# Expert stage of a decoder layer: second products and stacking placed ahead of the next tile's first products

## The chip, the cores and the metric

One core of one Trainium2 chip runs the whole layer in one launch. The metric is the device time in microseconds (us) of a launch. Before the change it was 2235.27 us, the median of 3 runs (2229.84 to 2235.81). The change touches only the last stage, the experts.

## The reference, cut to what matters

The layer takes 256 prompt tokens and 8 x 8 sample tokens, so 320 tokens of width 2048 in float32. After attention (h below) comes a mixture of experts: 4 groups of 8 experts, hidden width 256, and each token uses 2 of the 32 experts.

```python
hg = jnp.einsum('nd,edf->nef', ut, w_gate_e)
hu = jnp.einsum('nd,edf->nef', ut, w_up_e)
hid = (jax.nn.silu(hg) * hu * combine[..., None])
out = jnp.einsum('nef,efd->nd', hid, w_down_e)
y = h + out
```

The kernel computes an expert only for the tokens that chose it, yet it must read every expert's weights: 2048 x 512 numbers for gate and up (4.19 MB) and 256 x 2048 for down (2.10 MB), 6.29 MB for each of 32 experts.

## The kernel before, in words

**Tiles.** Tokens are sorted by expert into tiles of 32 slots (`TW`). There are 52 tiles (`NTILE`): one "base" tile for each of the 32 experts, and 20 "more" tiles for experts with over 32 tokens. `ORDER` is the fixed order in which they are worked on: base 0, 1, 2, 3, more 0, base 4, more 1, base 5, base 6, more 2, base 7, more 3, base 8, and so on. A more tile stands directly ahead of each of the bases 4, 5, 7, 8, 9, 11, 12, 13, 14, 16, 17, 18, 20, 21, 22, 24, 25, 26, 27 and 29. The bases 6, 10, 15, 19, 23, 28, 30 and 31 follow the base before them directly. A more tile that no token needs still runs through all engines; its weights and tokens are addressed past the end of the table and aren't fetched.

**Steps of a tile.** TensorE's program (`@block.tensor`) has four:
- `turn(n)`: transposes 128 gathered tokens (4 tiles) in four groups of four (L2168); VectorE (`keep`, L2270) scales each group into the array `u`.
- `first(i)`: the gate and up products of tile i, 32 matmuls of a tile in the trace (L2191). The 16 slices of the contraction come in four quarters; each quarter has its own load of 1 MB.
- `middle(i)`: ScalarE has copied the four partial sums out of the bank (L2245), and TensorE stacks and adds them (L2202). ScalarE then takes SiLU (L2249), VectorE multiplies (L2284).
- `second(i)`: the down products (L2219); VectorE copies the result (L2291), GpSimd's queue stores it (L2131).

**The order by hand.** Pass i of TensorE's loop issues `first(i)`, due `turn`s, `middle(i-1)`, `second(i-2)`. VectorE's loop has its own order to match. Nothing reorders at run time: an engine that waits holds up all that stands behind it in its program.

**The loads.** Gate-and-up weights have two buffers, down weights two; base n uses the buffer of base n-2 (expert 2 has buffers of its own, which the more tiles take over). SyncE's queue issues them in this fixed order, n = 3 to 33:

```python
for c in range(4):
    if c < 3: sp.wait_ge(gu_free, 3 * earlier(n) + c + 1)
    else:     sp.wait_ge(gu_done, AT["base", earlier(n)] + 1)
    load_gu(sp, e, a, n, c)
if n >= THIRD + 3:
    sp.wait_ge(dn_done, AT["base", earlier(n - 2)] + 1)
    load_dn(sp, e, a, n - 2)
```

So the queue carries gate-up of n (4 x 1 MB, L1890), then down of n-2 (2 MB, L1895), then gate-up of n+1. A quarter of gate-up n can be issued when `first` of base n-2 has used that quarter; `earlier(n)` is n-2 from n = 5 on. `second` of a base waits for its down weights on `e.dn_in` (L2212). GpSimd's queue carries the indirect loads of the more tiles (L2117, L2124), the token gathers (L2111) and the stores. After tile 51 the kernel loads the kept h (L2099), gathers every token's two rows (L2155), adds them (L2300) and writes y (L2103).

Of the kernel before, what the change touches and what calls it, by code (L numbers as in the profile page):

```python
# [27 lines left out]
KD = DM // P  # L28
# [1774 lines left out]
NTILE = NE + NX  # L1803
NY = 8
SLOTS_E = NTILE * TW
NGRP = NTILE // 4
# [12 lines left out]
THIRD = 2  # L1819


def share(n):
    return min(NX, (max(n - THIRD - 1, 0) * NX + NE // 2 - 1) // (NE - 4 - THIRD))


def slot(n):
    return n if n < THIRD else (n + 1) % 2


def turn_of(n):  # L1830
    return (n - 1) // 2 if n > THIRD else 0
# [6 lines left out]
ORDER = [x for n in range(NE) for x in [("more", o) for o in range(share(n - 1) if n else 0, share(n))] + [("base", n)]]  # L1838
TILE_OF = [n if kind == "base" else NE + n for kind, n in ORDER]
GROUPS = list(dict.fromkeys(t // 4 for t in TILE_OF))  # L1840
FIRST_USE = {g: min(i for i, t in enumerate(TILE_OF) if t // 4 == g) for g in GROUPS}
# [221 lines left out]
def experts_stage(nc, m, e, a):  # L2063

    with ExitStack() as ctx:  # L2065
        def sem(name):
            return ctx.enter_context(nc.semaphore(name))
        xg_in = e.xg_in
        xt_done, ut_ready = sem("xt_done"), sem("ut_ready")
        gu_x_in, dn_x_in = sem("gu_x_in"), sem("dn_x_in")  # L2070
        gu_done, part_ready, st_done, silu_ready, hid_ready = (
            sem("gu_done"), sem("part_ready"), sem("st_done"), sem("silu_ready"), sem("hid_ready"))
        dn_done, y_ready, y_free, back_in = (
            sem("dn_done"), sem("y_ready"), [sem(f"y_free{s}") for s in range(NY)], [sem(f"back_in{b}") for b in range(3)])
        add_step, gu_free = sem("add_step"), sem("gu_free")
# [82 lines left out]
        @block.tensor  # L2158
        def _(pe):
            def turn(n):  # L2160
                g = GROUPS[n]
                pe.wait_ge(xg_in, 16 * n + 16)
                for kg in range(4):
                    if n or kg >= 2:
                        pe.wait_ge(ut_ready, 4 * n + kg - 1)
                    for j in range(4):
                        k = 4 * kg + j
                        last = nc.tensor.transpose(m.bank[:, 2 + kg % 2, j * P:(j + 1) * P], e.xg[:, k * P:(k + 1) * P],  # L2168
                                                   m.c("ident"))
                    last.then_inc(xt_done, 1)  # L2170

            def first(i):
                kind, x = ORDER[i]
                t = TILE_OF[i]
                g = t // 4
                streamed = kind == "base" and x != THIRD
                u = e.ut_b[:, g % 2, :, :] if kind == "base" else e.ut_x
                w = e.wgu[:, slot(x), :, :] if streamed else e.wgu_x
                if kind == "more":
                    pe.wait_ge(gu_x_in, 16 * x + 16)  # L2180
                elif x == THIRD:
                    pe.wait_ge(e.third_in, 5 * 16)
                pe.wait_ge(ut_ready, 4 * GROUPS.index(g) + 4)
                if i >= 2:
                    pe.wait_ge(part_ready, i - 1)
                lo = t % 4 * TW
                for k in range(KD):
                    q = k % 4
                    if streamed and q == 0:
                        pe.wait_ge(e.gu_in[slot(x)][k // 4], 16 * (turn_of(x) + 1))  # L2190
                    last = nc.tensor.matmul(m.bank[q * TW:(q + 1) * TW, i % 2, :], u[:, k, lo:lo + TW], w[:, k, :],  # L2191
                                            start=(k < 4), stop=(k >= KD - 4))
                    if kind == "base" and q == 3 and k < KD - 1:
                        last.then_inc(gu_free, 1)
                last.then_inc(gu_done, 1)

            def middle(i):
                pe.wait_ge(part_ready, i + 1)
                if i >= 2:
                    pe.wait_ge(hid_ready, i - 1)  # L2200
                for f in range(4):
                    last = nc.tensor.matmul(m.bank[:, 4 + i % 2, f * TW:(f + 1) * TW], e.part[:, f * P:(f + 1) * P],  # L2202
                                            e.stack[:, :], start=True, stop=True)
                last.then_inc(st_done, 1)

            def second(i):
                kind, x = ORDER[i]
                pe.wait_ge(hid_ready, i + 1)
                if kind == "more":
                    pe.wait_ge(dn_x_in, 16 * x + 16)  # L2210
                elif x != THIRD:
                    pe.wait_ge(e.dn_in[slot(x)], 16 * (turn_of(x) + 1))  # L2212
                w = e.wdn[slot(x)] if kind == "base" and x != THIRD else e.wdn_x
                if i >= 2:
                    pe.wait_ge(y_ready, i - 1)
                for f in range(2):
                    for j in range(4):
                        cols = j * 512
                        last = nc.tensor.matmul(m.bank[j * TW:(j + 1) * TW, 6 + i % 2, :],  # L2219
                                                e.hid[:, i % 2, f * TW:(f + 1) * TW], w[:, f, cols:cols + 512],  # L2220
                                                start=(f == 0), stop=(f == 1))
                last.then_inc(dn_done, 1)

            n = 0
            for i in range(NTILE + 2):
                if i == 0:
                    turn(0)
                    n = 1
                if i < NTILE:
                    first(i)  # L2230
                while n < NGRP and FIRST_USE[GROUPS[n]] <= i + 1:
                    turn(n)
                    n += 1
                if 1 <= i <= NTILE:
                    middle(i - 1)
                if i >= 2:
                    second(i - 2)

        @block.scalar
        def _(act):  # L2240
# [15 lines left out]
        @block.vector  # L2256
        def _(dve):
            def keep(n):
                g = GROUPS[n]
                if g < NE // 4:  # L2260
                    u = e.ut_b[:, g % 2, :, :]
                    if g >= 2:
                        dve.wait_ge(gu_done, LAST_USE[g - 2] + 1)
                else:
                    u = e.ut_x
                    if g > NE // 4:
                        dve.wait_ge(gu_done, LAST_USE[g - 1] + 1)
                for kg in range(4):
                    dve.wait_ge(xt_done, 4 * n + kg + 1)
                    nc.vector.tensor_tensor(u[:, 4 * kg:4 * kg + 4, :],  # L2270
                                            m.bank[:, 2 + kg % 2, :].rearrange("p (k t) -> p k t", k=4),
                                            bc(m.p("norm_ffn")[:, 4 * kg:4 * kg + 4], P), ALU.mult).then_inc(ut_ready, 1)

            n = 0
            for i in range(NTILE + 2):
                while n < NGRP and FIRST_USE[GROUPS[n]] <= i + 1:
                    keep(n)
                    n += 1
                if 1 <= i <= NTILE:
                    j = i - 1  # L2280
                    dve.wait_ge(silu_ready, j + 1)
                    if j >= 2:
                        dve.wait_ge(dn_done, j - 1)
                    nc.vector.tensor_tensor(e.hid[:, j % 2, 0:2 * TW], m.bank[:, 4 + j % 2, 2 * TW:4 * TW],  # L2284
                                            e.sg[:, j % 2, :], ALU.mult).then_inc(hid_ready, 1)
                if i >= 2:
                    j = i - 2
                    dve.wait_ge(dn_done, j + 1)
                    if j >= NY:
                        dve.wait_ge(y_free[j % NY], 16 * (j // NY))  # L2290
                    nc.vector.tensor_copy(e.yt[j % NY], m.bank[:, 6 + j % 2, :]).then_inc(y_ready, 1)  # L2291
            dve.wait_ge(last_moved, 48)
            for b in range(3):
                dve.wait_ge(back_in[b], 32)
                for j in range(2):
                    w = (e.w_hi, e.w_lo)[j]
                    if j:
                        dve.wait_ge(add_step, 2 * b + 1)
                    hv = hb01[:, b, :] if b < 2 else hb[:, 2 * DM:KD * T]
                    nc.vector.scalar_tensor_tensor(out=hv, in0=got[b][j], scalar=w[:, b:b + 1], in1=hv, op0=ALU.mult,  # L2300
                                                   op1=ALU.add).then_inc(add_step, 1)
# [194 lines left out]
```

## Time and profile before

| what | value |
|---|---|
| median of 3 runs | 2235.27 us |
| the profiled execution's own time | 2228.23 us |
| its span in the trace | 2226.3 us |
| expert stage's first transposes to the last y written | about 1656 to 2226 us |
| TensorE matmul busy, of the span | 88% |
| 16 DMA engines, mean over the span | 276 GB/s |

The page divides the span into 40 slices of 55.7 us. The expert stage is the last ten of them: TensorE is busy 5 to 8 tenths in nine of them, where it was 9 before, and the DMA engines 9 tenths at about 400 GB/s. Microseconds in the rows are counted from the start of the span. A matmul group's "idle before" is the time that TensorE stood still ahead of it, and the name behind it is what ended the wait, where the trace shows it; "issue" says that it shows none.

### The profile page before, as it was taken

The page shows a single profiled execution, that of the slowest core. Times are in us where ns is not written, and L with a number is a line of the kernel's source. Part 1 is how long each engine was busy: PE and PEld are TensorE (multiplying, and loading weights), DVE is VectorE, ACT ScalarE, POOL GpSimd, SP SyncE. Part 2 cuts the span into 40 slices and gives each one's busy share as a digit, 9 for nine tenths or more (in the row PEclk, how much of TensorE's full clock was granted, in tenths as well). Part 3 has the DMA queues.
Part 4 walks back from the last instruction along what each step waited for, and adds up shares of the span by engine and source line. Part 5 has one row for each costly group of instructions (what it writes and reads, how often), then busy time and mean ns, then how long its engine had stood idle before and what let it go on. Part 6 is the DMA issues. An engine that isn't in the chain of part 4 may idle for free. (4 is left out here: it accounts for less than half of the span.)

```text
span 2226.3 us, 32066 instructions
## 1 busy us (share of the span) xinstructions
PE 1968.6 (88%) x12769; PEld 1192.7 (54%) x12769; DVE 538.1 (24%) x1130; ACT 235.7 (11%) x622; POOL 123.1 (6%) x158
## 2 busy tenths in 40 slices
PE   6999999999999999999999999999965677778872
PEld 5887677777766765554555556754432233333320
DVE  3545021232423552111111111110041011111112
ACT  0011111111111431000000010000010000000000
POOL 2000000000000000000000000000001112112211
PEclk9999999998999999999999999999978888889886
DMA  8753734332233219999999987437469999999998
GB/s 290 208 171 129 284 114 189 129 114 89 101 119 126 77 69 408 412 414 408 414 411 407 410 323 284 156 126 287 139 226 428 407 393 399 415 414 397 414 410 323
DMA packets 149133, 614.19 MB, mean 276 GB/s; under 512 B 31265, under 2 KB 66866, under 8 KB 111602
## 3 DMA queue, kind: packets, MB, share of 16 engines
q1 hardware_dynamic: 105186, 526.46, 60.2%
q0 software_dynamic: 26544, 69.71, 8.3%
q10 hardware_dynamic: 17256, 16.00, 2.4%
q8 instruction: 101, 1.65, 0.3%
q14 instruction: 46, 0.38, 0.1%
HBM read 702.30 MB, written 39.59 MB: 333 GB/s over the span
## 5 line engine op out<-in xcount | busy, mean ns | idle before, releaser
L558 PE MATMUL bank<-room 128*128 128x320 f32 x1408 | 385.4, 434 | 1.1 <-PEq L218 1.1
L558 PEld LDWEIGHTS bank<-room 128*128 128x128 f32 x1408 | 267.8, 191 | 111.9 <-issue 3.2
L1260 PE MATMUL bank<-room 128*128 128x320 f32 x704 | 213.1, 445 | 12.8 <-DVE room L1474 12.8
L2219 PE MATMUL bank<-room,par 128*32 128x512 f32 x832 | 126.9, 736 | 102.4 <-issue 97.0
L2191 PE MATMUL bank<-room,arena 128*32 128x512 f32 x1664 | 200.3, 623 | 13.0 <-DMA room<-in_w_gu,w_at 12.2
L1260 PEld LDWEIGHTS bank<-room 128*128 128x128 f32 x704 | 126.2, 189 | 96.5 <-issue 55.3
L1628 PE MATMUL bank<-room 128*128 128x320 f32 x512 | 140.1, 437 | 5.2 <-DMA room<-in_w_merge 5.2
L2191 PEld LDWEIGHTS bank<-room,arena 128*32 128x32 f32 x1664 | 60.4, 118 | 154.2 <-issue 134.7
L1628 PEld LDWEIGHTS bank<-room 128*128 128x128 f32 x512 | 98.4, 192 | 46.6 <-DMA room<-in_w_merge 5.4
L721 DVE RECIPROCAL room<-room 128x320 f32<-128x320 f32 x30 | 64.5, 2149 | 201.4 <-ACT room L695 201.4
L1667 PE MATMUL bank<-room,arena 128*128 128x512 f32 x256 | 111.7, 594 | 1.6 <-DVE arena L1752 1.6
L870 PE MATMUL bank<-room 128*128 128x320 f32 x320 | 106.7, 445 | 0.5 <-DVE room L1110 0.5
L2219 PEld LDWEIGHTS bank<-room,par 128*32 128x32 f32 x832 | 26.9, 123 | 147.5 <-issue 140.6
L1493 DVE TENSOR_REDUCE room<-bank 128x1 f32<-128x512 f32 x32 | 22.1, 691 | 261.8 <-PE bank L1283 261.8
L2291 DVE COPY arena<-bank 128x512 f32<-128x512 f32 x52 | 36.0, 692 | 203.4 <-PE bank L2219 200.6
L335 PE MATMUL bank<-room 128*128 128x256 f32 x384 | 84.3, 379 | 0.0
L1667 PEld LDWEIGHTS bank<-room,arena 128*128 128x128 f32 x256 | 48.0, 190 | 62.8 <-issue 60.6
L335 PEld LDWEIGHTS bank<-room 128*128 128x128 f32 x384 | 72.6, 190 | 11.2 <-issue 1.6
L2202 PEld LDWEIGHTS bank<-stack,arena 128*128 128x128 f32 x416 | 51.7, 195 | 33.5 <-issue 33.5
L1238 POOL DMA_DIRECT2D room<-in_w_gate x21 | 11.2, 532 | 1047.2 <-DVE room L1477 601.7
L1278 PE MATMUL bank<-arena,room 128*32 128x512 f32 x504 | 58.4, 596 | 9.9 <-DMA arena<-in_kv_k 9.2
L335 PE MATMUL bank<-arena,room 128*128 128x256 f32 x256 | 59.5, 392 | 8.1 <-DMA arena<-in_cmp_kv 8.1
(408 smaller groups left out, 1900.5 us busy)
## 6 DMA issues: line engine op xcount, KB each, us to landing
room<-in_w_gu SPq DMA_DIRECT2D x128, 1024.0 KB, 6.3
room<-in_w_dn SPq DMA_DIRECT2D x32, 2048.0 KB, 12.2
arena<-in_kv_v SPq DMA_DIRECT2D x88, 640.0 KB, 14.8
arena<-in_kv_k SPq DMA_DIRECT2D x84, 640.0 KB, 11.1
room<-in_w_proj SPq DMA_DIRECT2D x44, 1024.0 KB, 4.8
room<-in_w_merge SPq DMA_DIRECT2D x32, 1024.0 KB, 4.9
room<-in_kv_k SPq DMA_DIRECT2D x44, 640.0 KB, 10.5
room<-in_kv_v SPq DMA_DIRECT2D x40, 640.0 KB, 14.1
```

The costliest lines, as they stand in the source:

```text
L335: last = nc.tensor.matmul(out, w[:, l, :], src[l], start=(l == 0), stop=(l == HALF - 1))
L558: last = nc.tensor.matmul(m.bank[:, 2 + s % 2, 0:T], m.wring[:, s, k * P:(k + 1) * P], m.ut[:, k, :], start=(k == 0), stop=(k == KD - 1))
L721: step(nc.vector.reciprocal(rn[:, q, :], rn[:, q, :]))
L870: last = nc.tensor.matmul(m.bank[:, 6 + n % 2, 0:T], m.wring[:, n % 3, k * P:(k + 1) * P], m.ut[:, k, :], start=(k == 0), stop=(k == KD - 1))
L1260: last = nc.tensor.matmul(m.bank[:, 7, 0:T], w, m.ut[:, k, :], start=(k == 0), stop=(k == KD - 1))
L1278: nc.tensor.matmul(m.bank[rows(j), q, :], qp[:, b % 2, 96 * j + 32 * e:96 * j + 32 * e + 32], k[:, :, h * P:(h + 1) * P], start=(e == 0), ...
L1628: last = nc.tensor.matmul(m.bank[:, 2 * (j % 2) + k // FH, 0:T], m.wring[:, j % SLOTS, k * P:(k + 1) * P], src, start=(k % FH == 0), stop= ...
L1667: last = nc.tensor.matmul(m.bank[:, OB[half][2 * b + c], :], mix[:, k, b * P:(b + 1) * P], m.wring[:, n % SLOTS, i * 1024 + c * 512:i * 10 ...
L2191: last = nc.tensor.matmul(m.bank[q * TW:(q + 1) * TW, i % 2, :], u[:, k, lo:lo + TW], w[:, k, :], start=(k < 4), stop=(k >= KD - 4))
L2202: last = nc.tensor.matmul(m.bank[:, 4 + i % 2, f * TW:(f + 1) * TW], e.part[:, f * P:(f + 1) * P], e.stack[:, :], start=True, stop=True)
L2219: last = nc.tensor.matmul(m.bank[j * TW:(j + 1) * TW, 6 + i % 2, :], e.hid[:, i % 2, f * TW:(f + 1) * TW], w[:, f, cols:cols + 512], start ...
L2291: nc.vector.tensor_copy(e.yt[j % NY], m.bank[:, 6 + j % 2, :]).then_inc(y_ready, 1)
```

## The change

In TensorE's loop pass i becomes `second(i-2)`, `middle(i-1)`, `first(i)`, due turns. So between `first(i)` and `first(i+1)` there now stand the turns, `second(i-1)` and `middle(i)`; before, there stood the turns, `middle(i-1)` and `second(i-2)`. VectorE's loop is reordered to match (copy of tile i-2, product of tile i-1, then `keep`). `first` is split into `begin` (its waits) and `quarter` (four slices of the contraction); for tile 0 the first three quarters are placed inside `turn(0)`, each behind the transposes of the group after it. SyncE's, ScalarE's and GpSimd's programs are not touched.

```diff
             def turn(n):
-                g = GROUPS[n]
                 pe.wait_ge(xg_in, 16 * n + 16)
+                if n == 0:
+                    begin(0)
                 for kg in range(4):
                     if n or kg >= 2:
                         pe.wait_ge(ut_ready, 4 * n + kg - 1)
...
                     last.then_inc(xt_done, 1)
+                    if n == 0 and kg:
+                        pe.wait_ge(ut_ready, kg)
+                        quarter(0, kg - 1)
...
+            def quarter(i, kg):
...
+                if streamed:
+                    pe.wait_ge(e.gu_in[slot(x)][kg], 16 * (turn_of(x) + 1))
...
+                for k in range(4 * kg, 4 * kg + 4):
...
+                if kg == 3:
+                    last.then_inc(gu_done, 1)
+                elif kind == "base":
+                    last.then_inc(gu_free, 1)
+            def first(i):
+                if i:
+                    begin(i)
+                pe.wait_ge(ut_ready, 4 * GROUPS.index(TILE_OF[i] // 4) + 4)
+                for kg in range(0 if i else 3, 4):
+                    quarter(i, kg)
...
                 if i == 0:
                     turn(0)
                     n = 1
+                if i >= 2:
+                    second(i - 2)
+                if 1 <= i <= NTILE:
+                    middle(i - 1)
                 if i < NTILE:
                     first(i)
                 while n < NGRP and FIRST_USE[GROUPS[n]] <= i + 1:
                     turn(n)
                     n += 1
-                if 1 <= i <= NTILE:
-                    middle(i - 1)
-                if i >= 2:
-                    second(i - 2)
```

## Rows read from the trace of the kernel before

**Rows 1.** Stretches of the stage: busy us of each engine, clock share, DMA share, GB/s.
```profile
core 0: us, PE busy (x) PEld busy (x) DVE busy (x) ACT busy (x) POOL busy (x), PEclk, DMA share, GB/s
1650.00:1732.70 82.70, 44.70 (x328) 19.12 (x328) 14.60 (x34) 5.44 (x12) 9.37 (x10) 0.73 0.93 377
1732.70:2179.50 446.80, 348.10 (x2740) 143.06 (x2743) 68.30 (x132) 32.76 (x92) 82.15 (x92) 0.87 1.00 406
```
**Rows 2.** Waits on TensorE 1732:2180: who waited for whom, us in total, times, longest.
```profile
PE bank L2219 <- issue: 93.6, 18, 22.4
PE bank L2191 <- DMA room<-in_w_gu,w_at: 4.3, 2, 2.4
```
**Rows 3.** TensorE's timeline, bases 3 and 5: start, us, instructions, idle before.
```profile
1705.76 3.62 PE L2191 MATMUL bank<-room,arena 128*32 128x512 f32 x32
1709.31 1.08 PE L2202 MATMUL bank<-stack,arena 128*128 128x32 f32 x8
1732.74 3.64 PE L2219 MATMUL bank<-room,par 128*32 128x512 f32 x16 [22.36 <-issue]
1736.13 4.19 PE L2191 MATMUL bank<-room,arena 128*32 128x512 f32 x32
1743.00 3.62 PE L2191 MATMUL bank<-room,arena 128*32 128x512 f32 x32
1744.10 2.90 SPq L1890 DMA_DIRECT2D room<-in_w_gu  x4
```
**Rows 4.** Timeline around base 8: TensorE and the loads of gate-up 10, down 8.
```profile
1800.08 3.62 PE L2191 MATMUL bank<-room,arena 128*32 128x512 f32 x32
1801.27 2.82 SPq L1890 DMA_DIRECT2D room<-in_w_gu  x4
1804.43 0.33 SPq L1895 DMA_DIRECT2D room<-in_w_dn  x1
1824.13 3.64 PE L2219 MATMUL bank<-room,par 128*32 128x512 f32 x16 [4.34 <-issue]
```
**Rows 5.** The same columns as rows 1, one microsecond each, around that issue.
```profile
1798.00:1799.00 1.00, 1.00 (x12) 0.59 (x15) 0.55 (x2) 0.55 (x2) 0.60 (x1) 1.00 0.84 360
1799.00:1800.00 1.00, 1.00 (x12) 0.26 (x8) 0.00 (x0) 0.16 (x1) 0.70 (x2) 1.00 0.70 295
1800.00:1801.00 1.00, 1.00 (x16) 0.32 (x12) 0.67 (x1) 0.00 (x0) 0.81 (x1) 1.00 0.28 99
1801.00:1802.00 1.00, 1.00 (x16) 0.33 (x12) 0.02 (x1) 0.00 (x0) 0.88 (x1) 1.00 0.13 17
1802.00:1803.00 1.00, 1.00 (x12) 0.26 (x8) 0.00 (x0) 0.00 (x0) 0.90 (x2) 1.00 0.91 147
1803.00:1804.00 1.00, 1.00 (x11) 0.37 (x4) 0.00 (x0) 0.00 (x0) 0.00 (x0) 1.00 0.75 295
1804.00:1805.00 1.00, 0.72 (x7) 0.49 (x5) 0.61 (x1) 0.00 (x0) 0.00 (x0) 1.00 1.01 410
```
**Rows 6.** Timeline: a stacking and a first product at the low clock.
```profile
2076.25 1.76 PE L2202 MATMUL bank<-stack,arena 128*128 128x32 f32 x8
1694.39 6.26 PE L2191 MATMUL bank<-room,arena 128*32 128x512 f32 x32 [7.96 <-DMA room<-in_w_gu,w_at]
```
**Rows 7.** Timeline and one stretch: the first turning, tile 0, the first load.
```profile
1656.25 3.84 PE L2168 MATMUL bank<-cst,arena 128*128 128x128 f32 x16 [6.88 <-PEq L1900]
1660.88 3.64 PE L2191 MATMUL bank<-room,arena 128*32 128x512 f32 x16 [0.78 <-DVE arena L2270]
1662.87 0.33 SPq L1890 DMA_DIRECT2D room<-in_w_gu  x1
1654.00:1660.00 6.00, 3.75 (x16) 3.00 (x16) 2.08 (x3) 0.00 (x0) 0.00 (x0) 0.50 0.57 197
```
**Rows 8.** Timeline: second products of tiles 49 and 51, load of down 31.
```profile
2179.46 1.92 PE L2219 MATMUL bank<-room,par 128*32 128x512 f32 x16 [2.06 <-issue]
2181.43 0.33 SPq L1895 DMA_DIRECT2D room<-in_w_dn  x1
2189.41 1.92 PE L2219 MATMUL bank<-room,par 128*32 128x512 f32 x16 [1.40 <-issue]
```

More of the change, by code:

```diff
@@ L2170, in turn, with begin @@
                     last.then_inc(xt_done, 1)
-            def first(i):
+                    if n == 0 and kg:
+                        pe.wait_ge(ut_ready, kg)
+                        quarter(0, kg - 1)
+            def begin(i):
+                kind, x = ORDER[i]
+                if kind == "more":
+                    pe.wait_ge(gu_x_in, 16 * x + 16)
+                elif x == THIRD:
+                    pe.wait_ge(e.third_in, 5 * 16)
+                if i >= 2:
+                    pe.wait_ge(part_ready, i - 1)
+            def quarter(i, kg):
                 kind, x = ORDER[i]
@@ L2178, in first @@
                 w = e.wgu[:, slot(x), :, :] if streamed else e.wgu_x
[L2179 to L2183, printed above, removed]
-                if i >= 2:
-                    pe.wait_ge(part_ready, i - 1)
+                if streamed:
+                    pe.wait_ge(e.gu_in[slot(x)][kg], 16 * (turn_of(x) + 1))
                 lo = t % 4 * TW
-                for k in range(KD):
+                for k in range(4 * kg, 4 * kg + 4):
                     q = k % 4
-                    if streamed and q == 0:
-                        pe.wait_ge(e.gu_in[slot(x)][k // 4], 16 * (turn_of(x) + 1))
                     last = nc.tensor.matmul(m.bank[q * TW:(q + 1) * TW, i % 2, :], u[:, k, lo:lo + TW], w[:, k, :],
                                             start=(k < 4), stop=(k >= KD - 4))
-                    if kind == "base" and q == 3 and k < KD - 1:
-                        last.then_inc(gu_free, 1)
-                last.then_inc(gu_done, 1)
+                if kg == 3:
[8 more added lines that the diff above has]
+                    quarter(i, kg)
             def middle(i):
@@ L2228, in _ @@
                     n = 1
+                if i >= 2:
+                    second(i - 2)
+                if 1 <= i <= NTILE:
+                    middle(i - 1)
                 if i < NTILE:
@@ L2233, in _ @@
                     n += 1
-                if 1 <= i <= NTILE:
-                    middle(i - 1)
-                if i >= 2:
-                    second(i - 2)
         @block.scalar
@@ L2272, in keep @@
                                             bc(m.p("norm_ffn")[:, 4 * kg:4 * kg + 4], P), ALU.mult).then_inc(ut_ready, 1)
-            n = 0
+            keep(0)
+            n = 1
             for i in range(NTILE + 2):
-                while n < NGRP and FIRST_USE[GROUPS[n]] <= i + 1:
-                    keep(n)
-                    n += 1
+                if i >= 2:
+                    j = i - 2
+                    dve.wait_ge(dn_done, j + 1)
+                    if j >= NY:
+                        dve.wait_ge(y_free[j % NY], 16 * (j // NY))
+                    nc.vector.tensor_copy(e.yt[j % NY], m.bank[:, 6 + j % 2, :]).then_inc(y_ready, 1)
                 if 1 <= i <= NTILE:
@@ L2285, in _ @@
                                             e.sg[:, j % 2, :], ALU.mult).then_inc(hid_ready, 1)
[L2286 to L2291, printed above, removed]
+                while n < NGRP and FIRST_USE[GROUPS[n]] <= i + 1:
+                    keep(n)
+                    n += 1
             dve.wait_ge(last_moved, 48)
```

## The prediction

> **What bounds the kernel now.** I read the page by slices first (the stage stands out by a less busy TensorE under fully busy DMA engines), then the stretches, then TensorE's waits, then the timeline with the SyncE queue's issues beside it. From the landing of expert 3's down weights (1732.7) to that of expert 29's (2179.5) the 16 DMA engines are busy all the time and move 406 GB/s, while TensorE works 348 of 447 us [rows 1]. Of what TensorE waits there, 93.6 us in 18 waits stand ahead of the second products (L2219) and 4.3 us ahead of first products [rows 2]. The trace names no releaser for the 93.6 us; of the waits in `second` the product of the hidden values and the freed result bank are long past (the stacking before it ended 22 us earlier in the first case [rows 3]), so it is the down weights. The stage is a stream of weights: 26 bases, 4 to 29, in 446.8 us, 17.2 us each. TensorE's only duty is to free buffers early enough that the stream never breaks. Where it is late, the stream does break: gate-up 10 was issued at 1801.27, and DMA traffic had sunk to 99 and 17 GB/s just before [rows 4, 5].
>
> **Why the stream holds now.** SyncE's queue carries gate-up n+1, down n-1, gate-up n+2, down n. Gate-up n+2 needs `first` of base n. Before the change no second product of base n-1 stands ahead of `first` of base n; the latest needed down weights are those of n-2. When they land, gate-up n+1 and down n-1 are still in the queue, 6.29 MB, or 15 us at 417 GB/s. I take 417 as the full rate, an estimate from the 410 and 406 of rows 5 and 1, which both hold some idle; 15 us is more than TensorE needs.
>
> **The change, part by part.**
>
> *The reordered loop, the large term.* Take a more tile i between base n-1 (tile i-1) and base n (tile i+1). After `first` of the more tile now comes `second` of base n-1, then `middle(i)`, and only then `first` of base n. So gate-up n+2 cannot be issued until down n-1 has landed, and down n-1 is the last thing SyncE's queue holds. The queue runs empty once for each more tile that stands between two bases: 20 times. Where a base follows a base directly, `first` of base n stands ahead of `second` of base n-1, and nothing breaks.
>
> One break costs, from the last landing to full flow again:
> - `second`, `middle`, first quarter. After such a wait TensorE runs at the lower clock: 3.39 us from the start of `second` to what follows it 1732.74 to 1736.13 [rows 3]. `middle` takes 1.0 (its 1.08 less overlap) to 1.7 us [rows 3, 6]. From the start of `first` to the issue of the load it frees took 1.1 us at the high clock 1743.00 to 1744.10 [rows 3]; at the low one, with 6.26 us for the four quarters against 3.62 [rows 3, 6], 1.8. Together 5.5 to 6.9; I take 6.0, as the clock rises during it (the product after the cold `second` took 4.19 [rows 3]).
> - Restart. After the issue at 1801.27 the engines moved 17, 147, 295, then 410 GB/s in the following microseconds [rows 5]. Against 417 that is 0.7 + 0.65 + 0.3, so 1.7 us; 1.8 with a small sag after it.
> - Run-out. The 16 engines don't end together: 360, 295, 99 GB/s in the three microseconds ahead [rows 5], a shortfall of 1.2 us.
> - Against it, the store of a tile's result (0.26 MB, 0.6 us) falls into the gap.
>
> That is 8.4 us, times 20 = 168. The stretch already holds idle of its own, 446.8 x (1 - 406/417) = 11.8 us [rows 1], which I take as absorbed. First way: +156 us.
>
> The second way takes a whole cycle. From an issue into an empty queue to the start of `second` that had waited for the down weights behind it: 1801.27 to 1824.13, 22.9 us [rows 4]. That interval held two stores more than a cycle of two tiles and some gathered tokens, about 0.65 MB, 1.6 us off: 21.3. With the 6.0 us a cycle is 27.3 us; 20 such and 6 of 16.8 (direct followers, 417 instead of 406 GB/s) make 647 us against 446.8: +200. The ways differ by how far the last engine trails the mean; no row settles it, so I take the middle, +178.
>
> Sentences that the rest can do without: the rows put 1.7 us between an issue into an empty queue and full flow. The Trainium skill (DMA: Bandwidth & Descriptors, Specifications) gives about 0.6 us to the first byte for loads issued by SyncE; by that page alone the sum would be some 20 us less. The measured row decides. The same page (Rules for kernel authors) says to issue a transfer early and to wait on its semaphore late; the change moves a wait on a semaphore earlier, by one tile, and puts an issue behind it. No run here shows yet which of the two costs more.
>
> *Waits added elsewhere.* `middle(i)` now follows `first(i)` more closely, with `second(i-1)` (1.92 us at the high clock, [rows 8]) over ScalarE's copy of the sums, about 0.6 us: nothing. Only for tile 0 no second product covers it, about 1 us, and the queue is full by then. POOL's and SyncE's programs are as before. GpSimd's load of the down weights of a more tile is still issued after that tile's `first`, and is wanted after the next `first`; the wait of `second` for the base before gives it time. The turnings stand behind `first`, ahead of the waiting `second`, so a late gather now hides in that wait.
>
> *Tile 0 between its turnings.* Now gate-up 3 is issued at 1662.87, after turning, scaling and one cold quarter; the engines move only 197 GB/s in the six microseconds before 1660 [rows 7]. In the new order quarter 0 stands behind the second of four groups of transposes: 1656.25 + half of 3.84, then 1.7 cold, gives 1660.1. The stream starts 2.7 us earlier: -2.7, if the full queue keeps it; 0 if not.
>
> *The end.* `first` of tile 51 now comes behind `second` of tile 49. That `second` started at 2179.46, the load of down 31 followed at 2181.43, and the last `second` started at 2189.41 [rows 8]. The load still follows `second` of 49, but if this starts cold it takes 3.6 instead of 1.92 us: +1.7. Behind it 3.8 + 2 + 1.1 + about 1.4 us of `first`, `second`, `middle` and activation fit beside the load's 8 us. Bounds 0 to +4.
>
> **Sum.** 178 - 2.7 + 1.7 = +177 us. The profiled execution's own time was 2228.2 (span 2226.3 and 1.9 around it), which gives 2405. The median of the runs is 7 above the profiled one, so in its measure 2412; I say **2410**.
>
> **Rivals.**
> - *The break is shallow*, about 5 us each: the engines of the array that finish early leave their share to the last one, so down n-1 lands sooner, and both stores fall into the gap. 20 x 5 - 12 = +88, or 2323. For: stores are 13 MB in all. Against: from rows 5 the restart and TensorE's 5.5 us alone come to 7.2.
> - *The break is deep*: cycle 22.9 + 6.9 = 29.8. 20 x 29.8 + 6 x 16.8 - 446.8 = +250, 2485. For: rows 4 as they stand. Against: they hold extra stores.
> - *The other side, not slower.* Down weights have already landed when `second` is reached, so that doing it a tile earlier only frees buffers earlier; then the stream's own 11.8 us of idle and the 2.7 us at the start go: 2221. It decides at a landing that comes no later than the end of the more tile's `first`, some 4 us after the `first` before it. Against: 18 waits for these weights in the stretch, with two tiles' work standing ahead of them already [rows 2], and the one of 22.36 us [rows 3].
> - *The order doesn't bite*, because gate-up n+2 is issued by another release. Then within 0.3%. Against: the code ties each quarter to `first` of base n.
>
> **How the numbers follow.** Forecast 0.75, its own range 2365 to 2455 (+130 to +220: 20 x 7.3 less 12, and half way from 200 to the deep case). Shallow 0.11, deep 0.08, not slower 0.04, no bite 0.02. The 8-in-10 range is 2350 to 2460, leaving about 1 in 10 below and less above. A difference under 0.3% (7 us) can't be told from none here: faster 0.03, within 0.02, slower 0.95.
>
> **What would show it.** In the trace after: about 20 dips of DMA traffic to under 100 GB/s, each 7 to 10 us long; gate-up issues about 6 us behind the start of a cold `second` of a base; about 27 us between two bases with a more tile between, near 17 without; waits ahead of L2219 of 250 us or more; the first gate-up load near 1660; DMA rate in the stretch near 300 GB/s. If the rate stays above 390, or if gate-up n+2 is issued ahead of `second` of base n-1 at more tiles, the prediction is wrong.

## The result, and the profile after

The changed kernel takes 2393.52 us, the median of 4 runs (2389.79 to 2398.28), against 2234.47 us before: a ratio of 1.0717, 95% interval 1.0687 to 1.0746. It is 159 us slower. The forecast was 2410 with a range of 2350 to 2460.

The profiled execution after spans 2396.4 us, 170.1 more than before. In it the expert stage began 6.8 us later (first transposes at 1663.08 against 1656.25), in code that the change doesn't touch. The other 163.3 us are inside the stage.

First the page, in 40 slices of 59.9 us. The last twelve or so are the stage. Its DMA engines are busy 6 to 8 tenths in most slices and move about 300 GB/s, where it was 9 tenths and about 400 GB/s before.

```profile
PEclk9999999989999999999999999997778777877775
DMA  8664553323241299999999742646996868777777
GB/s 287 196 190 166 201 193 122 121 88 106 89 157 69 87 397 412 403 396 411 412 412 410 285 167 106 260 182 231 409 367 249 326 255 333 314 266 280 295 288 314
```

Then the stretches, cut at the second products of base 3 and of base 29 (columns as in [rows 1]), and TensorE's waits in the middle one (columns as in [rows 2]; `second` is now L2233, `turn` L2169).

```profile
1650.00:1730.80 80.80, 42.04 (x300) 18.90 (x300) 18.51 (x51) 5.16 (x10) 9.37 (x10) 0.73 0.86 354
1730.80:2346.30 615.50, 384.11 (x2736) 142.66 (x2737) 67.88 (x132) 37.73 (x92) 82.00 (x92) 0.77 0.77 299
```

```profile
PE bank L2233 <- issue: 236.9, 27, 20.3
PE bank L2169 <- DVE arena L2284: 4.2, 10, 0.4
```

Nearly the same bytes (184 MB, from 615.5 us at 299 GB/s; 181 before) take 615.5 us where they took 446.8 [rows 1]: +168.7. The waits ahead of `second` grew from 93.6 to 236.9 us [rows 2], and those ahead of `first` (4.3 before) are gone: TensorE no longer meets late gate-up weights, since it is itself what delays them. TensorE's own work grew by 36 us, from 348 to 384, for the same matmuls: the granted share of the clock fell from 0.87 to 0.77.

Two of the 20 breaks, one after the other: TensorE and SyncE's queue. L2216 is the stacking, L2197 the first products, L1890 gate-up loads, L1895 down loads.

```profile
1917.44 3.64 PE L2233 MATMUL bank<-room,par 128*32 128x512 f32 x16 [5.67 <-issue]
1921.01 1.35 PE L2216 MATMUL bank<-stack,arena 128*128 128x32 f32 x8
1922.29 3.64 PE L2197 MATMUL bank<-room,arena 128*32 128x512 f32 x32
1923.41 2.90 SPq L1890 DMA_DIRECT2D room<-in_w_gu  x4
1926.36 0.44 SPq L1895 DMA_DIRECT2D room<-in_w_dn  x1
...
1941.01 3.64 PE L2233 MATMUL bank<-room,par 128*32 128x512 f32 x16 [8.78 <-issue]
1944.57 1.50 PE L2216 MATMUL bank<-stack,arena 128*128 128x32 f32 x8
1946.01 3.64 PE L2197 MATMUL bank<-room,arena 128*32 128x512 f32 x32
1947.13 2.90 SPq L1890 DMA_DIRECT2D room<-in_w_gu  x4
```

Down weights land, `second` runs cold, then stacking, then the first quarter of `first`, and 6.0 and 6.1 us after the start of `second` the next load is issued. From the issue at 1923.41 to the next `second` it is 17.6 us. The second break in single microseconds (columns as in [rows 5]; the last number is GB/s):

```profile
1938.00:1939.00 1.00, 0.00 (x0) 0.00 (x0) 0.00 (x0) 0.00 (x0) 0.00 (x0) 0.50 1.10 442
1939.00:1940.00 1.00, 0.00 (x0) 0.00 (x0) 0.00 (x0) 0.00 (x0) 0.00 (x0) 0.50 0.78 263
1940.00:1941.00 1.00, 0.00 (x0) 0.03 (x1) 0.00 (x0) 0.00 (x0) 0.00 (x0) 0.50 0.31 59
1941.00:1942.00 1.00, 0.99 (x8) 0.37 (x12) 0.00 (x0) 0.00 (x0) 0.00 (x0) 0.50 0.28 115
1942.00:1943.00 1.00, 1.00 (x12) 0.28 (x8) 0.00 (x0) 0.00 (x0) 0.00 (x0) 0.50 0.22 90
1943.00:1944.00 1.00, 1.00 (x8) 0.00 (x0) 0.00 (x0) 0.00 (x0) 0.00 (x0) 0.50 0.00 0
...
1947.00:1948.00 1.00, 1.00 (x16) 0.28 (x11) 0.00 (x0) 0.00 (x0) 0.00 (x0) 1.00 0.00 0
1948.00:1949.00 1.00, 1.00 (x12) 0.26 (x8) 0.00 (x0) 0.00 (x0) 0.00 (x0) 1.00 0.92 147
1949.00:1950.00 1.00, 1.00 (x12) 0.42 (x5) 0.00 (x0) 0.29 (x1) 0.00 (x0) 1.00 0.97 401
```

TensorE is idle up to 1941, and then the DMA engines are idle while TensorE works: each waits for the other in turn. Such a dip, where the one-microsecond stretches stay below 300 GB/s but for single ones, comes 20 times between base 3 and base 29, and at each a more tile stands between two bases. Against 417 GB/s a dip loses 2.9 to 12.5 us of flow.

### The profile page after: what moved, and what is told of

It reads as the page before. It is cut to its first block and busy times, and to the rows that moved or that the text cites. A ratio compares the mean times of both kernels' runs of the same rounds, so it can differ in the third digit from the quotient of the medians.

```text
span 2396.4 us, 32069 instructions
## 1 busy us (share of the span) xinstructions
PE 2010.3 (84%) x12769; PEld 1193.5 (50%) x12769; DVE 537.5 (22%) x1130; ACT 241.0 (10%) x622; POOL 122.9 (5%) x158
## 5 line engine op out<-in xcount | busy, mean ns | idle before, releaser
L2233 PE MATMUL bank<-room,par 128*32 128x512 f32 x832 | 144.4, 828 | 248.0 <-issue 247.5
L2197 PE MATMUL bank<-room,arena 128*32 128x512 f32 x1664 | 208.7, 645 | 6.8 <-DMA room<-in_w_gu,w_at 6.8
L2233 PEld LDWEIGHTS bank<-room,par 128*32 128x32 f32 x832 | 30.5, 135 | 328.7 <-issue 328.0
L2197 PEld LDWEIGHTS bank<-room,arena 128*32 128x32 f32 x1664 | 51.2, 117 | 117.1 <-issue 107.0
L2216 PEld LDWEIGHTS bank<-stack,arena 128*128 128x128 f32 x416 | 59.6, 221 | 65.2 <-issue 63.5
L2216 PE MATMUL bank<-stack,arena 128*128 128x32 f32 x416 | 65.6, 306 | 0.7 <-ACT arena L2259 0.7
```

## The experiments

All times are compared with the kernel before, run on the same chip. Each diff is against the changed kernel and is shortened: "..." and plain words stand for lines left out. Where TensorE's loop is reordered, VectorE's is too, which isn't shown.

**e1_head_only.** Only tile 0's quarters between its turnings; the loops have the order of before.

```diff
-                if i >= 2:
-                    second(i - 2)
-                if 1 <= i <= NTILE:
-                    middle(i - 1)
                 if i < NTILE:
                     first(i)
                 (due turns)
+                if 1 <= i <= NTILE:
+                    middle(i - 1)
+                if i >= 2:
+                    second(i - 2)
```

> The order of before in every pass (first, turnings, middle of i-1, second of i-2), and only tile 0's quarters between its turnings. My theory (the whole loss is the weight stream running empty at the 20 more tiles) expects no loss here: 0 to -3 us against before (the first gate-up load is issued some 3 us earlier). The rival that the split of `first` into quarters or the later first gather costs something expects +2 us or more.

Measured: 2232.64 us, ratio 0.9992 (0.9982 to 1.0003): no difference that can be told. The first gate-up load comes 3.8 us after the first transpose here (3.9 in the changed kernel) instead of 6.6 [rows 7]; the time doesn't show it.

**e2_order_only.** The changed loops, without that placement.

```diff
-                if n == 0:
-                    begin(0)
...
-                    if n == 0 and kg:
-                        pe.wait_ge(ut_ready, kg)
-                        quarter(0, kg - 1)
```

> The reordered loop on TensorE and VectorE without the placement of tile 0's quarters inside its turnings. My theory expects all of the loss: +160 to +170 us against before, the stretch between the second products of base 3 and of base 29 at 615 us as in the changed kernel. A rival by which the placement at the start is at fault (it shifts the first loads) expects less than +100.

Measured: 2392.79 us, 1.071 (1.0676 to 1.0744). The reordered loops carry all of the loss. The stretch from base 3 to base 29:

```profile
1731.99:2347.35 615.36, 390.81 (x2737) 145.10 (x2737) 67.95 (x132) 37.74 (x92) 82.00 (x92) 0.77 0.77 297
```

**e6_half.** The order of before to pass 25, the changed one from pass 26 (base 16) on.

```diff
+                if i >= 26:
                     second(i - 2), middle(i - 1), first(i), due turns
+                else:
+                    first(i), due turns, middle(i - 1), second(i - 2)
```

> The order of before up to pass 25, the changed order from pass 26 (base 16) on, on TensorE and VectorE. 11 of the 20 breaks remain. My theory expects 11/20 of the loss, +80 to +95 against before, and dips of DMA traffic only after pass 26. A rival by which the early passes matter most (the first landings are the least even over the engines) expects under +60.

Measured: 2320.3 us, 1.0385 (1.0366 to 1.0404), +86 us for 11 of 20 breaks; 11/20 of 159 is 87. The two parts of the stretch, in one kernel:

```profile
1731.40:1930.00 198.60, 155.04 (x1216) 62.09 (x1216) 31.89 (x61) 14.24 (x40) 38.26 (x43) 0.87 1.00 405
1930.00:2269.10 339.10, 207.96 (x1480) 76.87 (x1481) 35.77 (x70) 20.51 (x50) 43.75 (x50) 0.77 0.76 297
```

**e7_stacking_only.** The stacking alone is moved ahead, the second products stay late.

```diff
-                if i >= 2:
-                    second(i - 2)
                 if 1 <= i <= NTILE:
                     middle(i - 1)
                 if i < NTILE:
                     first(i)
                 (due turns)
+                if i >= 2:
+                    second(i - 2)
```

> The changed kernel with only the stacking moved ahead: pass i is middle of i-1, first of i, turnings, second of i-2 (VectorE to match). So the stacking comes one tile earlier than before, the second products stay where they were before. My theory: no loss from the stacking, within 4 us of before. A rival that the activation's copy, now directly ahead of the stacking, holds TensorE up on every pass (0.7 us each) and slows the stream expects +10 to +35.

Measured: 2236.3 us, 1.0009 (0.9997 to 1.002). Moved alone, the stacking costs nothing that can be told, so the loss comes with the place of the second products.

**e5_two_quarters_ahead.** At each break two of the four quarters of `first` are placed ahead of `second`.

```diff
+                if late(i):            # base i directly behind a more tile
+                    ahead(i)           # begin(i), quarters 0 and 1
                 if i >= 2:
                     second(i - 2)
...
-                for kg in range(0 if i else 3, 4):
+                for kg in range(2 if late(i) else 0 if i else 3, 4):
```

> The changed kernel, but in the 20 passes of a base behind a more tile the first two of the four quarters of first of i are placed ahead of second of i-2; stacking and the other two quarters stay behind it. If the loss is the time in which the weight stream has nothing queued (about 9 us a break), 2.1 MB of gate-up, 5 us at 417 GB/s, are now queued when down n-1 lands, and the restart of 1.8 us falls under them too: 4 to 6.5 of each 9 us come back, 80 to 130 us in all, so +35 to +80 against before. The rival that a wait on TensorE costs the same wherever it stands as long as second precedes the end of first expects the full +160.

Measured: 2300.58 us, 1.0295 (1.0278 to 1.0312), +66 us. Of 159 us 93 come back, 4.6 for each break, with 2.1 MB more queued at each (5 us at 417 GB/s). A rival by which a wait costs the same wherever it stands ahead of the end of `first` expected all 159. The loss shrinks by about what the bytes left in the queue cover.

**e3_down_first.** TensorE as changed; on SyncE's queue down n-2 is issued ahead of gate-up n.

```diff
             for n in range(THIRD + 1, NE + 2):
+                if n >= THIRD + 3:
+                    sp.wait_ge(dn_done, AT["base", earlier(n - 2)] + 1)
+                    load_dn(sp, e, a, n - 2)
                 if n < NE:
...
-                if n >= THIRD + 3:
-                    sp.wait_ge(dn_done, AT["base", earlier(n - 2)] + 1)
-                    load_dn(sp, e, a, n - 2)
```

> The changed kernel with one edit on SyncE's queue: the down weights of n-2 are issued ahead of gate-up n instead of behind it. TensorE's order stays as changed. My theory says that the order of TensorE costs nothing by itself, only that the last thing in the queue is what TensorE waits for; with down n-1 ahead of gate-up n+1, and down n also issued by then, 6.3 MB or 15 us stay queued when down n-1 lands, against some 8 us that second, stacking, a quarter and the restart take. It expects before's time within 10 us, perhaps a few us less than before. The rival that the deeper chain on TensorE (second, stacking, first at the lower clock after each wait) costs the time whatever the queue holds expects +100 us or more still there.

Measured: 2254.9 us, 1.0102 (1.0086 to 1.0118). 138 of 159 us come back although TensorE's order is untouched: the deeper chain by itself is not the cost. The other 21 us were twice what I expected at most. The timeline shows where a break was left; the waiting `second` at 1924.24 is that of a more tile:

```profile
1905.10 1.90 PE L2233 MATMUL bank<-room,par 128*32 128x512 f32 x16
1906.12 1.03 POOL L2117 DMA_INDIRECT room<-in_w_gu,w_at  x1 [4.67 <-PE bank L2197]
1906.93 1.08 PE L2216 MATMUL bank<-stack,arena 128*128 128x32 f32 x8
1907.45 0.99 POOL L2124 DMA_INDIRECT room<-in_w_dn,w_at  x1 [0.30 <-issue]
...
1924.24 3.64 PE L2233 MATMUL bank<-room,par 128*32 128x512 f32 x16 [12.66 <-issue]
1927.81 1.92 PE L2216 MATMUL bank<-stack,arena 128*128 128x32 f32 x8
```

The more tile's down load, issued at 1907.45, carries nothing there (GpSimd's whole queue moved 0.65 MB until 1924.3; the weights would be 2.1 MB), and still `second` goes on only 16.8 us later. The rows of waits name no releaser, but the trace's list of transfers has this load landing 16.7 us after its issue, at 1924.15, 0.1 us ahead of `second`.

**e11_both_downs_first.** The kernel above, and on GpSimd's queue the more tile's down load ahead of the next more tile's gate-up load.

```diff
                 if kind == "more":
+                    load_more_dn(x)
                     if x + 1 < NX:
                         load_more_gu(x + 1)
-                    load_more_dn(x)
```

> The kernel with down n-2 ahead of gate-up n on SyncE's queue (which was 1.010 of before), and on GpSimd's queue the down load of more tile x is issued ahead of the gate-up load of more tile x+1 instead of behind it. In that kernel the remaining breaks follow second products of more tiles, which waited up to 12 us for a down load that carries nothing but stands behind a full queue. My theory: this wait takes the place of the one removed, and an issue some 5 to 10 us earlier takes most of it away: 0.995 to 1.004 of before. The rival that the remaining +21 us are the deeper chain on TensorE at the lower clock expects no change, 1.010.

Measured: 2236.31 us, 1.0015 (1.0004 to 1.0027). 18 of the 21 us come back. With both loads issued earlier, the changed order of TensorE costs 3 us.

**e4_late_at_more.** The changed order, but in the 20 passes at a break `second` stands behind `first` again.

```diff
-                if i >= 2:
+                if i >= 2 and not late(i):
                     second(i - 2)
                 middle(i - 1), first(i), due turns
+                if late(i):
+                    second(i - 2)
```

> The changed kernel, but in the 20 passes in which a base has a more tile directly ahead of it, second of i-2 stands behind first of i and the turnings again (on VectorE its copy too); the other 32 passes keep the changed order. My theory puts the whole loss on these 20 passes: it expects before's time within 6 us. The rival that every pass loses a little (deeper coupling of second to the activation just before it) expects 32/52 of the loss, about +100 us.

Measured: 2262.46 us, 1.0135 (1.0116 to 1.0155). 130 of 159 us come back; the 29 left are neither the 6 at most of my theory nor the 100 of the rival. Here too a `second` of a more tile stands ahead of a `first` and waits; its load, issued at 1880.61, landed 8.8 us later, at 1889.4, and the later loads are late with it:

```profile
1880.61 0.99 POOL L2128 DMA_INDIRECT room<-in_w_dn,w_at  x1 [0.30 <-issue]
...
1889.52 3.64 PE L2237 MATMUL bank<-room,par 128*32 128x512 f32 x16 [4.63 <-issue]
1893.09 1.92 PE L2220 MATMUL bank<-stack,arena 128*128 128x32 f32 x8
1894.93 5.31 PE L2201 MATMUL bank<-room,arena 128*32 128x512 f32 x32
```

**e13_late_more_too** and **e12_late_dnx_first** test this on e4_late_at_more: the one moves the `second` of more tiles back too, the other issues their down loads earlier.

```diff
 def late(i):
-    return ... ORDER[i][0] == "base" and ORDER[i - 1][0] == "more"
+    return ... (ORDER[i][0] == "base" and ORDER[i - 1][0] == "more" or ORDER[i - 2][0] == "more")
```

> The kernel e4_late_at_more (second of i-2 behind first of i in the 20 passes of a base behind a more tile; it kept +29 us, and I had expected it within 6 us), with second of i-2 behind first of i also in the passes in which tile i-2 is a more tile. My revised theory: what was left there is second of a more tile, now one tile earlier, waiting for a down load that carries nothing but stands behind the full queue, and first of the next tile behind it. It expects before's time within 5 us. The rival that the 0.7 us in which the stacking waits for ScalarE's copy (15 passes, 10.8 us in the trace of e4_late_at_more) and the changed order of the other passes cost the time expects +15 to +29.

> The kernel e4_late_at_more with the down load of more tile x issued ahead of the gate-up load of more tile x+1 on GpSimd's queue. Revised theory: this issue comes 1 us (where a gather stands ahead of it) to some 8 us earlier, the second product of the more tile waits less, and +29 us becomes +8 to +20. The rival that the more tiles' down loads don't matter expects +29 still.

In that order, measured: 2247.35 us, 1.006 (1.0042 to 1.0079), and 2256.78 us, 1.0114 (1.009 to 1.0139). I had expected the first within 5 us of before and the second at +8 to +20, so both fell short. Of the 29 us the first takes away 16, the second perhaps 5 (the intervals overlap). So moving the more tiles' seconds back is worth about half of what was left. It isn't shown that their wait is all of this half, as the stacking's waits for ScalarE's copy fell too, from 10.1 to 2.9 us (1660 to 2190). The other 13 us stay unexplained. The waits of `first` for gate-up loads of more tiles rose from 6.4 us in e4_late_at_more to 22.4 us in e13_late_more_too, but no run tests whether they are the cause.

**e9_head_down_first** and **e10_stack_down_first** were meant to beat both kernels. Both put down n-2 ahead of gate-up n (the diff of e3_down_first) and have tile 0's quarters between its turnings. The first keeps the order of before, the second that of e7_stacking_only.

> A version meant to beat both: the order of before in every pass, tile 0's quarters between its turnings, and on SyncE's queue down n-2 ahead of gate-up n. In the stretch of before, 406 GB/s against 417 leaves 11 us of idle, in dips ahead of a late first of a base; down n-2 needs no first and can now be issued in such a gap (2.1 MB, 5 us of cover each). My theory expects 0.995 to 0.999 of before. The rival that down weights issued earlier only push the gate-up weights later (TensorE then waits for those) expects 1.000 or more.

> The same with the stacking one tile earlier (pass i is middle of i-1, first of i, turnings, second of i-2), down n-2 ahead of gate-up n on SyncE's queue, tile 0's quarters between its turnings. The stacking alone made no difference, so the same 0.995 to 0.999 is expected; a rival by which the 0.7 us that the stacking waits for ScalarE's copy in each pass now shows, since the stream has less idle to hide it, expects 1.001 to 1.004.

Measured: 2231.82 us, 1.0001 (0.999 to 1.0012), and 2227.15 us, 0.9987 (0.9975 to 0.9998). For both I had expected 0.995 to 0.999. The first missed that; the second is the fastest kernel of the study, 3 us below before, at the edge of what can be told. Its waits over the stage show that the place of waiting moved:

```profile
PE bank L2197 <- DMA room<-in_w_gu,w_at: 65.5, 10, 16.2
PE bank L2233 <- issue: 29.9, 5, 11.5
```

Those ahead of `second` have gone down to 29.9 us (97.0 before), those for the gate-up loads of more tiles have risen to 65.5 (12.2 before). This is the rival's mechanism, but at no cost in time: from 1660 to 2190 the stream moves 409 GB/s here and 406 before.

## Why the prediction was right

**The mechanism.** The forecast rested on one reading: `second` of base n-1 ahead of `first` of base n makes the last queued transfer the one that TensorE waits for, at 20 places. e2_order_only and e7_stacking_only show that the loss comes with the move of the second products. The stacking costs nothing when it is moved alone; in each break it is part of the chain, with 1.1 to 1.9 us, and no run moves the second products without it. e6_half shows that the loss goes with the number of breaks; e5_two_quarters_ahead and e3_down_first that it goes with what is queued. The count of 20, the 6 us and the rate of 299 GB/s came as said. Three signs came less exactly: the dips, counted below 300 GB/s, are 6 to 15 us long and not 7 to 10; the first two of them don't fall below 168 and 132 GB/s; and the waits ahead of `second` are 236.9 us in the stretch, not 250 or more.

**The terms.** From `second` to the issue of the next load I took 6.0 us, bounds 5.5 to 6.9; over the 20 breaks it was 6.3 on average, 5.4 to 7.4. The 7 breaks that took 7.4, above my bound, had the whole chain at the lower clock: I had let the clock rise within it every time. A cycle at a break took 26.0 us on average (23.4 to 28.2), between my first way's 16.7 + 8.4 = 25.1 and my second way's 27.3; direct followers took 15.9 instead of 16.8. So 20 x 26.0 + 6 x 15.9 = 615. At 417 GB/s the 184 MB take 441 us; the other 174 us are idle, 8.7 a break, where I had 8.4. Split at the start of `second` and at the issue, the 8.7 us are 1.8 of run-out, 5.3 during TensorE's 6.3, and 1.6 of restart (averages over the 20 breaks). The restart is steady, 1.4 to 1.8. The run-out isn't: I took 1.2 us from one case, and it went from none to 4.4.

**The size.** In the stretch I forecast +178 and it was +169: the second way was mis-sized. From the issue to the next `second` I took 22.9 - 1.6 = 21.3 us; over the 20 breaks it was 26.0 - 6.3 = 19.7. The interval of before held more other traffic than the 1.6 us that I took off: SyncE's queue moved 7.42 MB from 1801.27 to 1824.13, 1.1 MB more than the 6.29 MB waited for. The rest was of gate-up 11, issued at 1816.27; in the changed kernel the queue moved just 6.29 MB between issue and `second` (four breaks read, those issued at 1828.07, 1923.41, 1947.13 and 2043.30). The first way alone would have given +156, low for a reason I had not put in its sum: some 2.6 MB (31.2 MB before against 28.6 up to base 3, from 377 x 82.7 and 354 x 80.8), most of it gate-up 6, had been loaded before base 3's down weights landed, and now follow them, 6 us. The other 6 us are the 0.3 more for each break. That the middle of the two ways lay near is in part luck: one missed by 13 us, the other by 31, on opposite sides.

**The start.** The first load came 2.75 us earlier, 2.7 forecast. It did not reach the end: e1_head_only can't be told from before. From the first transpose to `second` of base 3 the profile shows 67.8 us instead of 76.5, but 6 of these 9 us are the bytes above, moved and not saved. My sum had -2.7 here.

**The end.** From `second` of base 29 to the end of the span it is 50.1 us instead of 46.8: +3.3, forecast +1.7, bounds 0 to 4. `second` of tile 49 was cold and the stacking and `first` behind it too, 1.92 and 5.29 us:

```profile
2346.31 3.64 PE L2233 MATMUL bank<-room,par 128*32 128x512 f32 x16 [10.59 <-issue]
2349.88 1.92 PE L2216 MATMUL bank<-stack,arena 128*128 128x32 f32 x8
2351.73 5.29 PE L2197 MATMUL bank<-room,arena 128*32 128x512 f32 x32
2360.31 1.92 PE L2233 MATMUL bank<-room,par 128*32 128x512 f32 x16 [0.57 <-DVE par L2302]
```

**What I costed at nothing.** "GpSimd's load of the down weights of a more tile ... the wait of `second` for the base before gives it time." In the changed kernel that held, since the break hid it. Once e3_down_first and e4_late_at_more took the break away, this wait was next in line, for 18 of 21 and part of 29 us.

**Issue early, and the restart.** e3_down_first and e11_both_downs_first win back 138 and 156 us of the 159 by issuing earlier alone, with the wait where the change put it. This agrees with issuing early and waiting late (the Trainium skill, DMA: Bandwidth & Descriptors, Rules for kernel authors). For the restart: after the issue at 1947.13 the engines moved 0 GB/s in the rest of that microsecond, 147 in the next and 401 in the one after, so 1.6 us are lost, near the 1.7 of [rows 5]. The first data came 0.9 to 1.1 us after the issue (none up to 1948.0, 205 GB/s from there to 1948.2). The same page's 0.6 us to the first byte (Specifications) is less than both, and the measurement decides.

## What to carry to other kernels

In a stage that streams weights through a fixed queue, list at each wait of the consumer what is queued behind the transfer it waits for: if nothing is, and the next issue needs work behind that wait, each such place costs the run-out, the chain and a restart, 8.7 us here. Moving a consumer earlier needs its loads moved earlier too, on every queue, even those that carry nothing. And a stream at 406 of 417 GB/s (417 is an estimate) has 12 us to give in 450, an upper bound on what reordering its consumer could have gained there.

## What the runs showed of the hardware

An indirect load whose rows all lie past the end of the table moves no weights, yet it lands late beside a full stream: 16.7 us after its issue at 1907.45 in e3_down_first, where the engines moved 411 GB/s meanwhile, and 2.1 us after its issue at 2011.58 in the changed kernel, where they moved 1 GB/s. The flow ends unevenly after a drain of 6.4 MB: 442, then 263, 59, 115 and 90 GB/s in successive microseconds from 1938, before two with none. And the lower clock cost 36 us of matmul time in the stretch: behind waits of 2.75 to 20.3 us `second` took 3.2 to 3.64 us instead of 1.9.
